# First latent blocks split ahead of the norm, entry tiles of the expansions in pairs, last norm's rows transposed behind the contraction

## The diff under test

Three parts. In `kva`, the second-gain split of blocks 0 to 3 is done ahead of the first latent tile's eviction and ahead of the norm's row, and that of blocks 4 to 7 behind the first latent tile; VectorE waits for the norm's row only at the third tile. At the entry of each of the four expansions (`up`), output tiles 0 and 1 run as a pair: steps 0 to 6 of tile 0, steps 0 to 6 of tile 1 with the sums of squares after its step 3, then step 7 of both, then the norm's row. At the end, the last contraction is unrolled, its first seven rows are transposed right behind it into three side banks and one stream bank, VectorE squares the last block, TensorE adds it to GpSimd's sums of the other seven, and ScalarE and VectorE scale two parts each, which the sync engine's queue stores.

```diff
...
@@ -511,6 +512,11 @@
 
         def mb_after(item):
             return MB_ORDER.index(item) + 1
+
+        OUT_BANK = misc[0:3] + [stream[(ST["mlpd1"].t0 + 4) % R]]
+
+        def out_columns(q, half):
+            return vbuf[:, 1024 * q + 512 * half:1024 * q + 512 * (half + 1)]
 
         def unit_step(x):
             return divmod(x - UNIT0_B, 3) if x >= UNIT0_B else (-1, -1)
@@ -573,6 +579,11 @@
                 sweep(sp, s, lambda s, i, g: [load(s, i, 4 * s.bpg, g * s.bpg + b)
                                               for b in range(s.bpg)], peel=False)
 
+            for half in range(2):
+                for q in range(2):
+                    sp.wait_ge(out_scaled if q else S["out_copied"], half + 1)
+                    sp.dma_start(out[P * q:P * (q + 1), 512 * half:512 * (half + 1)],
+                                 out_columns(q, half)).then_inc(S["out_stored"], 16)
             sp.wait_ge(S["out_stored"], 16 * 4)
 
 
...
@@ -894,11 +903,36 @@
             def up(name, t0, first=None):
                 s = ST[name]
 
+                def two_tiles(src):
+
+                    for g in range(2):
+                        bank_free(s, None, g)
+                    for k0, k1 in ((0, DT - 1), (DT - 1, DT)):
+                        for g in range(2):
+                            dst = stream[(s.t0 + g) % R][:, 0:512 if src["both"] else T - src["t0"]]
+                            slot = (s.n0 + g) % R
+                            pe.wait_ge(S["lo_ready"], s.n0 + g + 1)
+                            for k in range(k0, k1):
+                                src["ready"](k)
+                                w = slice(k * P, (k + 1) * P)
+                                if src["both"]:
+                                    ins = mm2(dst, w_lo[:, slot, w], w_hi[:, slot, w], src["mh"](k),
+                                              src["both"](k), k == 0, k == DT - 1)
+                                else:
+                                    ins = mm3(dst, w_lo[:, slot, w], w_hi[:, slot, w], src["mh"](k),
+                                              src["ml"](k), k == 0, k == DT - 1)
+                                if g == 1 and k == 3:
+                                    stat_sums(NORM[name], t0)
+                            if k1 == DT:
+                                ins.then_inc(S["block_done"], 1)
+                    rb_sums(NORM[name], t0)
+
                 def group(s, i, g):
-                    spread_norm = (lambda: rb_sums(NORM[name], t0)) if i is None and g == 1 else None
-                    product(s, i, g, middle=spread_norm, **from_x(s, t0 if first is None else first))
+                    src = from_x(s, t0 if first is None else first)
                     if i is None and g == 0:
-                        stat_sums(NORM[name], t0)
+                        two_tiles(src)
+                    elif i is not None or g >= 2:
+                        product(s, i, g, **src)
                 sweep(pe, s, group, peel=True)
 
             def down(name, t0, nk, stride, sem_, base):
@@ -1330,18 +1364,37 @@
             for g in range(3, 8):
                 product(wo, None, g, **from_heads(att_c, META))
             up("mlp1", META)
-            down("mlpd1", META, F2T, 256, mlp["lo"], F2T)
-
-
-            stat_sums(8, META)
-            for n in range(4):
-                q, half = n % 2, n // 2
-                pe.wait_ge(hg_ready, 4 * (half + 1))
-                pe.wait_ge(S["tile_read"], ST["mlpd1"].t0 + 8)
-                for k in range(4):
-                    ins = pe.transpose(stream[n][:, P * k:P * (k + 1)],
-                                       qk[:, 4 * half + k, TOK["AB"[q]][0]:TOK["AB"[q]][1]], ident)
-                ins.then_inc(S["out_turned"], 1)
+
+            def turn_row(k):
+
+                half = k // 4
+                pe.wait_ge(hg_ready, k + 1)
+                for q, tt in enumerate("AB"):
+                    ins = pe.transpose(OUT_BANK[2 * half + q][:, P * (k % 4):P * (k % 4 + 1)],
+                                       qk[:, k, TOK[tt][0]:TOK[tt][1]], ident)
+                if k % 4 == 3:
+                    ins.then_inc(S["out_turned"], 1)
+
+            s = ST["mlpd1"]
+
+            def hidden_ready(k):
+                pe.wait_ge(mlp["lo"], F2T + k + 1)
+            for g in range(8):
+                product(s, None, g, lambda k: wide_h[:, 256 * k:256 * (k + 1)],
+                        lambda k: wide_l[:, 256 * k:256 * (k + 1)], META, hidden_ready, F2T,
+                        lambda k: split_w[:, :, 256 * k:256 * (k + 1)])
+            for k in range(7):
+                turn_row(k)
+            pe.wait_ge(S["squares"], 8)
+            pe.wait_ge(last_squared, 1)
+            for tt in "AB":
+                lo = TOK[tt][0]
+                pe.matmul(misc[3][:, TT[tt]:TT[tt] + 1], acc[:, lo:lo + P], ones[:, 0:1],
+                          start=True, stop=False)
+                ins = pe.matmul(misc[3][:, TT[tt]:TT[tt] + 1], sq_t[:, lo:lo + P], ones[:, 0:1],
+                                start=False, stop=True)
+            ins.then_inc(S["stat_sums"], 1)
+            turn_row(7)
 
         GAIN = {"wo_a": ("ln_ffn_g", 0), "down0": ("kv_norm_g", 0), "wo_b": ("ln_ffn_g", 8),
                 "down1": ("norm_mix_g", 0), "gout": ("norm_mlp_g", 0), "mlpd0": ("kv_src_g", 0),
@@ -1728,10 +1781,13 @@
                    .then_inc(c_hi, 1)
 
             def kva_after(s, i, g):
+                if g == 0:
+                    second(s, 0)
                 if g < 2:
                     read(s, i, g)
                     latent(g, ckh[:, g, :], "kv_a_g", g)
-                second(s, g)
+                if g == 0:
+                    second(s, 1)
             stage("kva", kva_after)
 
             def qa_after(s, i, g):
@@ -1802,17 +1858,11 @@
                 act.activation(qk[:, g, META:T], h[:, g, META:T], ACT.Copy,
                                scale=vcol("final_g", None, 0, g)).then_inc(hg_ready, 1)
             stage("mlpd1", last, straight=True)
-            for n in range(4):
-                q, half = n % 2, n // 2
-                act.wait_ge(S["rnorm"], 9)
-                act.wait_ge(S["out_turned"], n + 1)
-                act.activation(vbuf[:, 1024 * q + 512 * half:1024 * q + 512 * (half + 1)],
-                               stream[n][:, :], ACT.Copy, scale=rcol(8, q))\
-                   .then_inc(S["out_copied"], 1)
-                act.wait_ge(S["out_copied"], n + 1)
-                act.dma_start(out[P * q:P * (q + 1), 512 * half:512 * (half + 1)],
-                              vbuf[:, 1024 * q + 512 * half:1024 * q + 512 * (half + 1)])\
-                   .then_inc(S["out_stored"], 16)
+            act.wait_ge(S["rnorm"], 9)
+            for half in range(2):
+                act.wait_ge(S["out_turned"], half + 1)
+                act.activation(out_columns(0, half), OUT_BANK[2 * half][:, :], ACT.Copy,
+                               scale=rcol(8, 0)).then_inc(S["out_copied"], 1)
 
 
         @block.gpsimd
@@ -1830,7 +1880,8 @@
             def token_squares(name, t0):
 
                 base = 0 if name == "x" else ST[name].t0
-                for m in range(DT):
+                tiles = DT - 1 if name == "mlpd1" else DT
+                for m in range(tiles):
                     pool.wait_ge(S["tile_read"], base + m + 1)
                     if m == 0:
                         done(pool, pool.tensor_tensor(acc[:, t0:T], h[:, m, t0:T], h[:, m, t0:T],
...
@@ -2060,10 +2111,6 @@
                 dve.wait_ge(S["rb_sums"], inst + 1)
                 dve.tensor_copy(rb[:, t0:T], misc[3][:, t0:T]).then_inc(S["rb_ready"], 1)
                 own("rb_ready", inst + 1)
-
-            def norm(name, t0):
-                mean_squares(NORM[name], t0)
-                norm_row(NORM[name], t0)
 
             def norm_and_block(s, t0):
 
@@ -2737,7 +2784,10 @@
 
             def kva_after(s, i, g):
                 if g == 0:
-                    norm("kva", META)
+                    mean_squares(NORM["kva"], META)
+                    second(s, 0)
+                if g == 2:
+                    norm_row(NORM["kva"], META)
                 made(s, i, g)
                 bk = out_of(s, g)[:, 0:256]
                 if g < 2:
@@ -2857,7 +2908,18 @@
             residual_stage("wo_c", META)
             hidden(1)
             residual_stage("mlpd1", META, straight=True)
-            mean_squares(8, META)
+            dve.wait_ge(S["tile_read"], ST["mlpd1"].t0 + 8)
+            dve.wait_ge(S["squares"], 8)
+            dve.tensor_tensor(sq_t[:, META:T], h[:, 7, META:T], h[:, 7, META:T], ALU.mult)\
+               .then_inc(last_squared, 1)
+            dve.wait_ge(S["stat_sums"], 8)
+            dve.tensor_scalar(ms_all[:, 24:26], misc[3][:, 0:2], 1.0 / D, EPS, ALU.mult, ALU.add)\
+               .then_inc(S["mean_sq"], 1)
+            dve.wait_ge(S["rnorm"], 9)
+            for half in range(2):
```

(10 more changed lines are left out.)

## What the kernel has to compute

```python
def layer_2(x, ...):                  # second block; x comes from the first block
    h = x                             # 256 tokens, d_model = 1024
    for l in range(2):
        hn = rmsnorm(h, norm_mix_g[l])
        h = h + (gmlp_mixer(hn, ...) if l == 0 else mla_mixer(hn, kv, positions, ...))
        h = h + sq_relu_mlp(rmsnorm(h, norm_mlp_g[l]), mlp_w1[l], mlp_w2[l])
        if l == 0:
            kv = shared_latent_kv(h, positions, ...)
    return rmsnorm(h, final_norm_g)

def rmsnorm(x, g):
    xf = x.astype(jnp.float32)
    y = xf * lax.rsqrt(jnp.mean(xf * xf, axis=-1, keepdims=True) + EPS)
    return (y * g.astype(jnp.float32)).astype(x.dtype)

def shared_latent_kv(h, positions, src_g, w_kv_a, kv_a_g, w_kv_b):
    hn = rmsnorm(h, src_g)
    ckv = hn @ w_kv_a                                   # 1024 -> 256 + 64
    c_kv, k_pe = ckv[..., :KV_LORA], ckv[..., KV_LORA:]
    c_kv = rmsnorm(c_kv, kv_a_g)
    ...

def mla_mixer(hn, kv, positions, w_q_a, q_g, w_q_b, w_o):
    cq = rmsnorm(hn @ w_q_a, q_g)                       # 1024 -> 384
    ...

def sq_relu_mlp(hn, w1, w2):                            # 1024 -> 4096 -> 1024
    return jnp.square(jax.nn.relu(hn @ w1)) @ w2
```

## Where the time went without the edit

| | |
|---|---|
| time, median of 3 (lowest, highest) | 1336.24 us (1331.98, 1336.36) |
| the profiled execution: time, span | 1334.42 us, 1332.6 us |
| mean granted TensorE clock, share of full speed | 0.986 |
| TensorE matmul busy | 1294.6 us (97%) |
| VectorE busy | 979.5 us (73%) |
| ScalarE busy | 670.4 us (50%) |
| GpSimd busy | 492.1 us (37%) |
| TensorE's share of the chain that ended last | 88% |
| mean DMA rate | 157 GB/s |

### One profiled run, no edit

The page is one execution under the profiler, slowest core; times in us unless marked ns, Lnnn a source line. Parts: engine busy times, 40 slices in busy tenths (PEclk is TensorE's granted clock), DMA queues, the critical chain, the costliest instruction groups (busy, mean ns, idle before and its releaser), DMA issues.

```text
span 1332.6 us, 26971 instructions
## 1 busy us (share of the span) xinstructions
PE 1294.6 (97%) x8908; PEld 1192.0 (89%) x8908; DVE 979.5 (73%) x1565; ACT 670.4 (50%) x1102; POOL 492.1 (37%) x455
## 2 busy tenths in 40 slices
PE   7999999999999979999999999999999999999997
PEld 6988999999999979999888898888888877888886
DVE  5586799975666649999765687799856764899553
ACT  5435555554555645666544454445444563454442
POOL 1142555541212106555321032388411101789222
PEclk9999999999999979999999999999999997999999
DMA  8731566666633305666566555666677441566762
GB/s 218 155 96 31 152 181 173 172 175 173 176 111 96 111 17 159 189 187 183 172 199 211 164 168 165 183 189 187 178 208 191 133 124 47 172 184 187 209 191 69
DMA packets 404227, 209.46 MB, mean 157 GB/s; under 512 B 21576, under 2 KB 398704, under 8 KB 404128
## 3 DMA queue, kind: packets, MB, share of 16 engines
q1 hardware_dynamic: 402144, 204.29, 53.6%
q0 software_dynamic: 784, 2.51, 0.9%
q10 hardware_dynamic: 1216, 1.55, 0.4%
HBM read 207.24 MB, written 1.27 MB: 156 GB/s over the span
## 4 chain that ended last, share of the span: by engine, by line
PE 88%; DVE 7%; issue 2%; ACT 1%; POOL 1%; DMA 1%; ACTq 0%; SPq 0%; POOLq 0%; DVEq 0%
PE bank L595 23%; PE bank L589 14%; PE bank L591 14%; PE bank L590 14%; PE bank L596 12%; PE bank L735 2%; DVE w_lo L2020 1%; PE bank L694 1%; PE bank L1128 1%; PE bank L1130 1%; PE bank L1129 1%; PE bank L722 1%; PE bank L983 1%; PE bank L970 1%; DMA w_raw<-in_w_in_a_dram 1%
## 5 line engine op out<-in xcount | busy, mean ns | idle before, releaser
L2020 DVE TENSOR_TENSOR w_lo<-w_raw,w_hi 128x1024 fp32r<-128x1024 f32 x391 | 501.2, 1295 | 36.5 <-ACT w_hi L1364 35.4
L1364 ACT ACTIVATE w_hi<-w_raw 128x1024 fp32r<-128x1024 f32 x391 | 410.4, 1052 | 127.6 <-PE bank L596 66.4
L589 PE MATMUL bank<-split_x,w_lo 128*128 128x272 f32 (+2 forms) x1128 | 328.8, 291 | 2.5 <-DVE w_lo L2270 1.6
L591 PE MATMUL bank<-split_x,w_hi 128*128 128x272 f32 (+2 forms) x1128 | 322.2, 286 | 0.0
L590 PE MATMUL bank<-split_x,w_hi 128*128 128x272 f32 (+2 forms) x1128 | 322.1, 286 | 0.0
L595 PE MATMUL bank<-split_w,w_hi 128*128 128x512 f32 x880 | 308.5, 394 | 0.6 <-POOL split_w L1864 0.5
L596 PE MATMUL bank<-split_w,w_lo 128*128 128x256 f32 x880 | 247.0, 281 | 0.0
L589 PEld LDWEIGHTS bank<-split_x,w_lo 128*128 128x128 f32 x1128 | 211.7, 188 | 5.5 <-issue 2.0
L590 PEld LDWEIGHTS bank<-split_x,w_hi 128*128 128x128 f32 x1128 | 211.8, 188 | 0.3
L591 PEld LDWEIGHTS bank<-split_x,w_hi 128*128 128x128 f32 x1128 | 211.8, 188 | 0.3
L595 PEld LDWEIGHTS bank<-split_w,w_hi 128*128 128x128 f32 x880 | 165.7, 188 | 38.2 <-POOL split_w L1864 0.8
(11 more groups left out here) (289 smaller groups left out, 1834.6 us busy)
## 6 DMA issues: line engine op xcount, KB each, us to landing
w_raw<-in_mlp_w_dram SPq DMA_DIRECT2D x256, 256.0 KB, 3.2
w_raw<-in_w_up_dram SPq DMA_DIRECT2D x176, 256.0 KB, 3.3
w_raw<-in_w_down_dram SPq DMA_DIRECT2D x64, 256.0 KB, 3.4
w_raw<-in_a_w_in_dram SPq DMA_DIRECT2D x64, 256.0 KB, 3.5
w_raw<-in_w_in_a_dram SPq DMA_DIRECT2D x34, 256.0 KB, 4.6
w_raw<-in_w_kv_b_dram SPq DMA_DIRECT2D x32, 256.0 KB, 3.2
w_raw<-in_a_w_out_dram SPq DMA_DIRECT2D x32, 256.0 KB, 3.2
w_raw<-in_w_down_dram SPq DMA_DIRECT2D x32, 192.0 KB, 4.1
```

The lines of the kernel that those rows point to most:

```text
L589: pe.matmul(dst, lo, mov_h, start=first, stop=False)
L591: return pe.matmul(dst, hi, mov_h, start=False, stop=last)
L1364: act.activation(w_hi[:, n % R, :], w_raw[:, n % R, :], ACT.Copy)\
L2020: dve.tensor_tensor(w_lo[:, n % R, :], w_raw[:, n % R, :], w_hi[:, n % R, :].bitcast(F32), ALU.subtract)\
```

## A guess before measuring

The prediction took TensorE, busy for 97% of the span, to bound the kernel. Its terms 1.8 + 1.2 + 0.9 + 2.4 = 6.3 us, taken from 1336.2 us, gave 1330 us, range 1326 to 1334.

## On the chip

The edit saved 0.8% of the run time.

| | before | changed | ratio (95% interval) |
|---|---|---|---|
| time, median (executions) | 1332.9 us (5) | 1322.98 us (5) | 0.992 (0.9897 to 0.9943) |
| the same again, on a later occasion | 1332.32 us (17) | 1324.59 us (6) | 0.9932 (0.9911 to 0.9953) |
| the profiled execution, time | 1334.42 us | 1324.53 us | |
| its span | 1332.6 us | 1322.7 us | |
| its mean granted TensorE clock | 0.986 | 0.988 | |

The change makes the kernel 7.7 to 9.9 us faster by the medians, 9.1 to 10.7 us by the ratios. Single executions of either kernel spread over 4 to 9 us, the shorter ones at a higher mean granted clock (the changed kernel's 1320.42 us at 0.993, its 1326.56 us at 0.986), so a difference of medians can depart from the ratio by some 2 us. In the kernel's code after the change the lines are numbered anew: L600 to L602, L606 and L607 are the matmuls L589 to L591, L595 and L596 of before.

The account below looks back on a forecast made before the run.

Parts of the forecast that it names:

- the latent stage: Latent stage: of TensorE's 2.0 us wait for low halves of the second-gain blocks, 1.8 us was to go.
- the tail: Kernel's end: first scaling near 1326.0, last 0.7 us later instead of 3.5 us; with two more issues, 2.4 us gained.
- all three places: Where TensorE waits and the change can win: latent stage 1.8 us, expansion entries 1.2 and 0.9 us, tail 2.4 us.
- the starting time: Time of the kernel before, 1336.2 us, from which the forecast subtracted its 6.3 us.
- the expansion entries: Entries of the expansions: 1.2 us of the 2.5 us split_x waits, plus 0.9 us, half the last expansion's lost clock work.
- The fear of a late norm row: Four expansions: late norm row delays fifth tile's weight block, about 2 us wait each plus low clock, adding 15 us.

## Afterwards

### Why the forecast had the direction right and the size wrong

The main cause of the gain: TensorE, the busy engine, no longer waits for the second-gain blocks in the latent stage (2.0 us) nor 2.3 us ahead of the last transposes, and it waits less at the entries of the expansions; the low clock that had followed the waits at the last expansion and in the tail is gone with them, and at the end two engines share the scalings. Against the trace of the kernel before this gives 2.8 us in the latent stage, 3.6 us at the expansions and 2.0 us in the tail, together 8.4 us. The measured times fell by 9.9 us (1332.9 to 1322.98) and, on a second occasion, by 7.7 us (1332.32 to 1324.59).

That it is these three parts is shown by eight traces: of the kernel before, of each part alone (one trace each), and of the changed kernel as it is (twice), without its pairs, and with matmuls added elsewhere. Each stretch is short where its part is in the program and long where it is not (us from start to start, or to the end of the span):

| stretch | without the part | with it |
|---|---|---|
| latent stage: first latent tile to the column sums behind the first query tile | 15.08, 15.09, 15.63 | 12.29 to 12.33 (5 traces) |
| first expansion, up to its contraction | 135.00 (4) | 134.79 (4) |
| second expansion | 128.05 to 128.06 (4) | 128.04 to 128.05 (4) |
| third expansion (without the trace that has matmuls added there) | 91.04 to 91.07 (4) | 90.29 (3) |
| last expansion | 93.09, 94.56, 94.59, 96.13 | 91.93 to 91.98 (4) |
| tail: last matmul of the contraction to the end | 11.1, 11.1, 11.9 | 9.0 to 9.1 (5) |

The times of the parts alone are a weaker witness. They gained 3.3, 3.9 and 2.8 us by the ratios (0.9975, 0.9971 and 0.9979, each with an interval of some 2.5 us to either side), and 1.1, 3.0 and 1.9 us by the medians; the sums, 10.0 and 6.0 us, only bracket what the whole change gained.

The forecast was 6.3 us less and 1330 us, with a range down to 1326 us. The sign and all three places were right. The steps that failed are two terms: the starting time, 1336.2 us, which was 3.3 us too high, and the expansion entries, put at 2.1 us and worth 3.6 us. With the latent stage (1.0 us too low) and the tail (0.4 us too high) the three places gave 2.1 us more than forecast. That makes 5.4 of the 7.0 us between 1330 and 1322.98 us; the other 1.6 us can't be put down to the change. On the second occasion the miss was 5.4 us, where the same account gives 3.9 + 2.1 = 6.0 us. Point by point:

- *Starting time.* The forecast subtracted from 1336.2 us, a median of three. The same kernel's median was 1332.9 us over five executions and 1333.37 us over 35, single ones lying between 1328.2 and 1336.3 us. That put the forecast 3.3 us too high before any term of the sum; that the three were high ones was chance.
- *Latent stage, 1.8 us.* Mechanism right, size low: 2.8 us. The waits listed add up to 2.0 us, but the first query tile's matmuls were also spaced out between them: the first of each block's three was followed after 0.13 to 0.22 us, where 0.12 us is the rule now. That it waited for VectorE's low half there is likely but not shown. From its first matmul to the sums behind it the tile took 1047.28 - 1042.09 = 5.2 us before and 1044.88 - 1042.04 = 2.8 us after; a further 0.4 us went at its start.
- *Expansion entries, 1.2 us of waiting and 0.9 us of clock.* Both were too low. Waiting: the first expansion gained 0.2 us, the second nothing, the third 0.75 us (a wait of 0.5 us there is gone), and the last 1.1 us, if it is compared with the one trace without pairs in which the clock did not fall (93.09 to 91.9 us; the waits fell from 1.9 to 1.2 us). That is 2.1 us. Clock: the forecast gave half of 1.7 us because two shorter gaps were to remain at the last expansion. They did (0.7 and 0.5 us), and yet the clock stayed at 1.00 there in all four traces with the pairs; without them it fell in three of four. The low clock had cost the kernel before 1.5 us (94.56 against 93.09 us), so all of it was gained and not half. The whole step at the last expansion was 2.6 us. With only the pairs taken out of the changed kernel, the waits of 1.9 us were followed by 3 us at 0.50 and 4 us at 0.55, and the kernel took 1329.61 instead of 1324.59 us. In the changed kernel the pairs are thus worth about 5 us by the times and by the traces (4.2 us at the last expansion and 1.0 us at the first and third). This is the largest error of the sum: 1.5 us against the trace of the kernel before, up to 3 us where the clock falls for longer.
- *Tail, 2.4 us.* 2.0 us in the trace, but by other steps. The forecast priced 14 transposes at 0.20 us; that was the price at a granted clock of 0.78 falling to 0.50, behind 2.3 us of idle TensorE. At a clock of 1.00 they took 0.12 us each, and the sums of squares behind them began 1.0 us sooner after the contraction, not at the same time as the forecast had it. Counted from the contraction's last matmul, the first scaling began 0.6 us earlier than before and the last one ended 3.4 us earlier. The stores took 1.4 us of that back: they are four issues on one queue, 1.83 us in a row, and the span ends 3.8 us after the last scaling, where it was 2.4 us. For the two issues more the forecast had counted about 0.4 us.
- *The fear of a late norm row.* With the row made behind both entry tiles, the fifth tile's weight block might have come late, for 1345 us. No wait for a weight block appears at any expansion's entry in the changed kernel.

What the first pair of traces showed besides, 2.84 us in the third attention, isn't the change's work as far as the runs tell: it goes with how long TensorE's clock was low there. Over the same 22 us of the trace the mean granted clock was 0.69 in the kernel before, 0.84 and 0.77 in two traces of the changed kernel, and 1.00 in a kernel whose program differs from the old one only in the tail. The low stretch was 13.6, 7.0, 10.1 and 0 us long, and from the column sums to the last expansion it took 91.05, 88.21, 89.58 and 85.76 us. So it varies between executions of the same program. The Trainium skill, "TensorE: Matmul & The Clock Gate", section "Part 1: The HAM clock gate", says that the chip watches TensorE's activity in windows that run freely and don't start with the kernel. That agrees with the 0.84 and 0.77 for one program, and with the 1.00 and 0.69 for two that are the same up to there; the windows themselves are in none of the traces.

Two things stay open. How much of the gap between 7.7 and 9.9 us is this chance, since the intervals (6.3 to 11.9 us and 7.6 to 13.7 us) overlap. And why the clock fell for longer behind the last expansion's wait in the kernel without the pairs than in the kernel before; that all of its 12 executions lay between 1328.7 and 1331.1 us suggests that it did so each time, but only one was traced there.

### What to carry to other kernels

A wait of 2 us on a saturated TensorE has two prices: the wait, and the half clock that may follow it, here 0, 1.7 and 3.3 us of lost work behind the same wait. Filling the wait with work that is ready (the second tile's steps, the transposes) cut the wait and, in every trace here, kept the clock at 1.00 behind it, and a duration read behind such a wait is not the price of the same instruction in a dense stretch. Take a baseline from more than three executions. Compare two traces stretch by stretch, each from the same instruction to the same instruction: chance in one stretch can hide a gain in another (the 1.0 us of the earlier expansions) or look like one (the third attention).

### What the runs showed of the hardware that was not expected

- The same 2.0 us wait in the latent stage was followed by a clock of 1.00 in the kernel before and by 0.60 and 0.55 over 8 us in the kernel with the pairs alone.
- With 20 more matmuls ahead of it, a contraction that nothing else changed took 90.44 us instead of the 88.74 or 88.75 us of the seven other traces, at a granted clock of 1.00; a step of two matmuls took 0.353 instead of 0.347 us. One trace showed it; the cause was not looked for.
- Four stores on the sync engine's queue took 1.83 us in a row, 0.36 to 0.45 us each, where ScalarE's queue had taken 0.34 to 0.37 us for one.
